# Down-projection tiles of a mixture of experts issued from ScalarE's queue instead of SyncE's

**Profiler page.** How to read it: one execution, slowest core, us unless ns; L and a number is a source line. 1 busy time by engine, 2 the same in 40 slices (tenths; PEclk the granted TensorE clock), 3 DMA queues, 4 the chain that set the end, 5 groups by cost and what they waited for, 6 DMA issues and landing times.

```text
span 1236.1 us, 15292 instructions
## 1 busy us (share of the span) xinstructions
PE 1156.8 (94%) x5450; PEld 515.5 (42%) x5450; DVE 264.5 (21%) x676; ACT 182.1 (15%) x345; POOL 34.3 (3%) x53
## 2 busy tenths in 40 slices
PE   6998999889999989999989898999899989898997
PEld 5886887663333323333323232333233323233332
DVE  7965225132111111111101020211111111111111
ACT  2042352021111111111111110111111111011110
POOL 4121000000000000000000000000000000000000
PEclk9999999989999999999989898999999989899999
DMA  7745329958999999999999999999999999999994
GB/s 176 208 133 73 103 68 316 352 175 311 400 415 415 416 416 415 415 416 415 415 416 415 415 415 393 418 416 416 415 416 415 415 415 416 415 416 415 415 414 178
DMA packets 121225, 435.83 MB, mean 353 GB/s; under 512 B 22896, under 2 KB 43424, under 8 KB 96608
## 3 DMA queue, kind: packets, MB, share of 16 engines
q1 hardware_dynamic: 120528, 433.65, 90.0%
q0 software_dynamic: 672, 1.86, 0.5%
HBM read 432.72 MB, written 1.57 MB: 351 GB/s over the span
## 4 chain that ended last, share of the span: by engine, by line
PE 58%; SPq 19%; DMA 18%; issue 2%; DVE 2%; ACT 1%; DVEq 0%; ACTq 0%
DMA arena<-in_b_up 17%; PE bank L908 17%; PE bank L939 15%; SPq L310 11%; PE bank L588 5%; PE bank L608 5%; SPq L304 4%; PE bank L562 3%; PE bank L804 3%; PE bank L832 2%; SPq L418 2%; SPq L379 2%; PE bank L858 1%; PE bank L873 1%; PE bank L776 1%
## 5 line engine op out<-in xcount | busy, mean ns | idle before, releaser
L908 PE MATMUL bank<-arena 128*64 128x512 f32 x2048 | 444.9, 592 | 0.0
L908 PEld LDWEIGHTS bank<-arena 128*64 128x64 f32 x2048 | 146.0, 137 | 293.0 <-issue 293.0
L939 PE MATMUL bank<-arena 128*64 128x512 f32 x1024 | 253.4, 652 | 0.8 <-ACT arena L1156 0.8
L1550 DVE TENSOR_SCALAR arena<-bank 128x256 f32<-128x256 f32 x64 | 26.9, 420 | 728.8 <-PE bank L908 728.8
L939 PEld LDWEIGHTS bank<-arena 128*64 128x64 f32 x1024 | 76.8, 150 | 156.1 <-issue 156.1
L562 PE MATMUL bank<-arena 128*128 128x128 f32 (+1 forms) x450 | 80.6, 306 | 18.3 <-DVE arena L1195 9.0
L562 PEld LDWEIGHTS bank<-arena 128*128 128x128 f32 (+1 forms) x450 | 53.0, 152 | 100.9 <-issue 86.5
L1149 ACT ACTIVATE arena<-arena 128x512 f32<-128x512 f32 x32 | 20.2, 632 | 466.7 <-DVE arena L1551 466.7
L804 PE MATMUL bank<-arena 1*64 1x512 f32 x256 | 39.7, 692 | 43.3 <-DMA arena<-in_b_up 43.2
L858 PE MATMUL bank<-arena 128*64 128x512 f32 x256 | 63.4, 617 | 1.3 <-DVE arena L1532 1.3
L873 PE MATMUL bank<-arena 64*128 64x512 f32 x256 | 63.6, 615 | 0.7 <-ACT arena L1161 0.7
(11 more groups left out here) (280 smaller groups left out, 584.7 us busy)
## 6 DMA issues: line engine op xcount, KB each, us to landing
arena<-in_w_up SPq DMA_DIRECT2D x192, 1024.0 KB, 17.1
arena<-in_w_down SPq DMA_DIRECT2D x128, 1024.0 KB, 19.4
arena<-in_w_up SPq DMA_DIRECT2D x128, 512.0 KB, 18.1
arena<-in_w_in SPq DMA_DIRECT2D x16, 1024.0 KB, 6.1
arena<-in_w_out SPq DMA_DIRECT2D x4, 1024.0 KB, 9.3
arena<-in_w_proj_ssm SPq DMA_DIRECT2D x8, 256.0 KB, 9.4
arena<-in_w_proj_att SPq DMA_DIRECT2D x2, 1024.0 KB, 11.6
arena<-in_x SPq DMA_DIRECT2D x2, 512.0 KB, 3.9
```

Of the source, the lines that this page charges most:

```text
L908: last = pe.matmul(B[n][64 * h:64 * h + 64, :], xg[:, k, :], up_w[parity][k][h][:, 512 * n:512 * n + 512], start=False, stop=(k == order[- ...
L939: last = pe.matmul(B[3][64 * n:64 * n + 64, :], actT[:, k % 4, k // 4, :], dn_w[parity][k // 2][:, k % 2, 512 * n:512 * n + 512], start=(k ...
```

**Timings so far.**

- time, median of 3: 1237.31 us (1235.37 to 1238.95)
- profiled execution: 1237.82 us, span 1236.1 us
- busy: PE, DVE, ACT, POOL: 1156.8, 264.5, 182.1, 34.3 us
- HBM read: 432.72 MB, 351 GB/s over the span
- weight transfers on SP's queue: up 192 of 1 MiB and 128 of 0.5 MiB; down 128 of 1 MiB
- from issue to landing, median: up 17.1 us (1 MiB), down 19.4 us
- PE's idle time ahead of L804, put down to the bias transfer: 43.2 us
- lowest DMA rates near the turn, 2 us slices from 764 us: 203, 320, 381 GB/s

**Reference program.**

```python
def expert_block(args):                     # rows of the tokens that chose expert e
    xb, e = args
    hup = xb @ w_up[e] + b_up[e]            # w_up[e]: 1024 x 2048
    glu = jnp.minimum(hup[:, 0::2], SWIGLU_LIMIT)
    lin = jnp.clip(hup[:, 1::2], -SWIGLU_LIMIT, SWIGLU_LIMIT)
    act = glu * jax.nn.sigmoid(SWIGLU_ALPHA * glu) * (lin + 1.0)
    return act @ w_down[e] + b_down[e]      # w_down[e]: 1024 x 1024
...
out = jnp.zeros_like(xf).at[row_tok].add(ys * row_w[:, None].astype(ys.dtype))
```

**Change tried.** The four down transfers of a block leave SyncE's program and are issued by ScalarE, on ScalarE's own queue. They go out right behind ScalarE's copy of the down products of the block two before, which used the same buffers. SyncE keeps bias and up tiles, in their old order. ScalarE's loop is unrolled by two, since the buffers alternate, and it reads the experts' numbers from the table. `load_dn` stays in SyncE's program for blocks 0 and 1 alone.

```diff
@@ SyncE
-            def load_downs(b, e, parity):
-
-                for j in range(KT // 2):
-                    sp.wait_ge(s["dn_used"], 4 * b - 8 + j + 1)
-                    load_dn(b, e, parity, j)
...
             load_ahead(2, 2, 0)
-            load_downs(2, 2, 0)
...
                 load_up(b, this, 0)
                 load_ahead(b + 1, after, 1)
-                load_downs(b + 1, after, 1)
                 load_up(b + 1, after_up, 1)
                 load_ahead(b + 2, later, 0)
-                load_downs(b + 2, later, 0)
...
                 load_up(b, this, 1)
-                load_downs(b, this, 1)
                 load_ahead(b + 1, after, 0)
                 load_up(b + 1, after_up, 0)
-                load_downs(b + 1, after, 0)
                 load_ahead(b + 2, later, 1)
             last = expert_of(last_b)
             load_up(last_b, last, 1)
-            load_downs(last_b, last, 1)
@@ ScalarE
                 act.wait_ge(s["dn_used"], 4 * b + 4)
                 act.activation(y_s, B[3][:, :], ACT.Copy).then_inc(s["ysb"], 1)
 
+            def load_downs(b, e, parity):
+
+                act.wait_ge(s["dn_used"], 4 * b - 4)
+                for j in range(KT // 2):
+                    act.dma_start(dn_w[parity][j],
+                                  w_dn[bass.ds(e, 1), 2 * P * j:2 * P * (j + 1), :]
+                                  .rearrange("o (k p) n -> p (o k) n", p=P)).then_inc(dn_in[parity][j], 16)
+
+            def expert_of(b):
+                return act.value_load(table_row[0:1, bass.ds(3 * b, 1)], min_val=0, max_val=E - 1)
+
...
             expert_block(0)
+            load_downs(2, 2, 0)
...
-            with act.Fori(1, last_b) as b:
+            with act.Fori(1, last_b - 2, 2) as b:
+                after, later = expert_of(b + 2), expert_of(b + 3)
                 expert_block(b)
+                load_downs(b + 2, after, 1)
+                expert_block(b + 1)
+                load_downs(b + 3, later, 0)
+            expert_block(last_b - 2)
+            load_downs(last_b, expert_of(last_b), 1)
+            expert_block(last_b - 1)
             expert_block(last_b, last_block=True)
```

**Effect.** Change in run time: +0.92%.

The changed kernel takes 1249.34 us (median of 4 runs, 1247.33 to 1251.24) against 1238.13 us before (median of 4, 1235.37 to 1239.97): ratio 1.0092, 95% interval 1.0067 to 1.0118. It is slower by about 11 us. The profiled execution took 1247.33 us, 2.0 us under the median; its span is 1245.5 us, 9.4 us more than before.

The account below looks back on a forecast made before the run. Transfers were taken to bound the kernel, at 30.2 us a block. The last-but-one up phase ending at about 1194 us plus about 47.5 us of TensorE work gave 1241; less 3 us, about 1238.5 us, range 1225 to 1249.

Parts of the forecast that it names:

- the transfers set the pace, and the bytes and the rate stay: Steady stretches: transfers, not TensorE, set the pace; 12.58 MB a block at 415 to 416 GB/s, 30.2 us, unchanged.
- the end gets longer since up tiles land last: End of the kernel: down tiles come a block earlier, up tiles land last; 1241 us, 4 to 5 us more than before.
- the bytes still to come at the end of the last-but-one up phase: Near the end: some 8 to 10 MB, 22 to 24 us, still to come, placing that moment at about 1194 us.
- the rest of the block: Behind the last-but-one up phase: 15.3 us, part of about 47.5 us of TensorE work with 13.76 and 18.5 us.
- some 3 us would be won at two places: Start and turn of the order: some 1 us gained at the start, about 2 us from the dip at the turn.
- the waits for the bias would mostly go: TensorE's 43.2 us of bias waits should mostly go as bias passes down tiles, with waits for up tiles in their place.
- ScalarE's issuing costs nothing: ScalarE's issues fall in the up phase, where it has nothing else to do for 13.76 us, and should cost nothing.
- expected nothing else between 330 and 1190 us: Middle of the kernel: no gain between 330 and 1190 us beyond the dip at the turn, about 2 us.

**Why the prediction was wrong.**

The main cause is the order in which the weights arrive. From block 17 on (the turn), the kernel before loads a block's down tiles behind its up tiles; the change lets them go out a block and more ahead of use to the end. TensorE thereby lost a lead of about one block's down tiles, and had more work left when the last weights arrived. When it had finished the up tiles of the last-but-one block (its up phase), 7.15 MB were still to come, against 12.02 MB before. Two runs show that this order is the cause. The kernel before, on its one queue, took 1250.35 us instead of 1241.30 us when only its down tiles behind block 16 were put ahead of the bias and up tiles. And the changed kernel, with the down tiles of block 2 and from block 17 on put back into SyncE's queue in the old order, took 1239.21 us beside the same 1241.30 us, with the other 14 blocks still on ScalarE's queue; block 2 put back alone had left it at 1.0075 times the kernel before.

The forecast was 1238.5 us, with a range from 1225 to 1249 us; 1249.34 us lies just above it. Point by point:

- Right: the transfers set the pace, and the bytes and the rate stay. The rate of the steady stretches was 415 to 416 GB/s in both kernels. The Trainium skill, "DMA: Bandwidth & Descriptors", section "Issuing engines are not separate DMA queues", says that transfers started by several engines run on the same 16 DMA engines, and that starting them on several engines saves only the time it takes to issue them. The trace agrees: 416 GB/s with one queue, 416 with two at 480 to 640 us.
- Right in mechanism, wrong in size: that the end gets longer since up tiles land last, by 4 to 5 us. The step that failed is the bytes still to come at the end of the last-but-one up phase. They were put at 8 to 10 MB, 22 to 24 us (at 415 GB/s 8 MB are 19.3 us, so that the sum used the upper end), which placed that moment at 1194 us. They were 7.15 MB, 17.2 us, and it lay at 1199.9 us: taken back from the 1217 us at which the forecast let the weights end, 17.2 us give 1199.8. Behind it TensorE had 45.6 us of work instead of 47.5, since the rest of the block took 13.4 us and not 15.3.
- Against the kernel before, that moment lies 12.8 us later (1199.9 against 1187.1 us): 4.87 MB (11.7 us) more had been taken in, and the transfers were about 1 us behind. 3.4 us come back after it (45.6 us instead of 49.0), since before TensorE waited there 1.65 us for the last block's bias, and behind that wait its down products took 8.42 us instead of 7.02. 12.8 - 3.4 = 9.4 us, the difference of the spans.
- Wrong: that some 3 us would be won at two places where the transfers had paused, at the start and at the turn. The pause at the turn closed (1.5 us), but a new one opened at 300 to 320 us, since block 2's down tiles wait for all of block 0's products and their copy, no longer for one tile each. It cost 4.2 us there and 2.7 us over 250 to 400 us, so that the transfers lost about 1 us instead of winning 3. With these tiles back on SyncE's queue the rate there rose from 316 to 397 GB/s; the time, 1249.29 us beside 1240.36 us for the kernel before, does not show what that is worth.
- Wrong: that the waits for the bias would mostly go. The bias still stands behind up tiles, which now share the transfers with a second queue; where TensorE waited for it, it took 22 to 26 us to land, against 10 to 14 us before, and the waits rose from 43.2 to 50.5 us. That these waits are not what made the kernel slower was shown: with the bias on ScalarE's queue they were zero, 75.5 us of waits for up tiles came in their place, and the kernel still took 1247.44 us beside 1240.36 us of the kernel before.
- Right: ScalarE's issuing costs nothing that can be measured. Four issues took 2.00 us at 1187 us, in an up phase of 13.7 us, and with 14 blocks issued by ScalarE the kernel was as fast as before (1239.21 us beside 1241.30 us).

Together this accounts for the miss. To the 1238.5 us, 5.9 us come for the later end of the last-but-one up phase and 3 us for the gain that did not come, and 1.9 us go for the shorter rest of the block: 1245.5 us, the span. The sum of the forecast was one of spans and was given as a time, which was 1.8 us more in this run; the median of the four runs lies another 2.0 us higher.

The place where the loss is made could have been read from the kernel before: its source changes the order at block 16, and its timeline has four blocks of 27.1 us from there on, where the transfers need 30.2 us for a block. The prediction saw this place only as a pause in the transfers of 2 us to be won, expected nothing else between 330 and 1190 us, and counted the end by itself.

What stays open: whether an order with the down tiles late can be had over ScalarE's queue. Issued one block later there, they came too late: 32.8 us of waits for down tiles, 1248.19 us. An issue between the two points was not tried.

**What to carry to other kernels.**

What the second queue changed here, with the transfers saturated, was the order in which bytes arrive. So write down for the last pieces of work what is needed last, and see that those bytes are the last to land. One queue can lose that order too, when its program issues early what is needed late: that alone cost 9 us here. On two queues that share the rate, down tiles issued early took the place of more urgent bytes, and down tiles issued one block later arrived too late. A wait that ends every block of a saturated loop need not be worth its length: take it away and see whether it comes back at the next tile, as most of it did here.

**What the runs showed that was not expected.**

With both queues filled, they share almost evenly. The changed kernel's two queues from 1188 to 1198 us, q1 SyncE's and q10 ScalarE's (packets, MB, share of the 16 engines):

```profile
q1 hardware_dynamic: 493, 2.24, 55.3%
q10 hardware_dynamic: 487, 1.90, 47.5%
```

So the down tiles, issued while many up tiles were waiting, did not queue up behind them: they took nearly half of the rate. The Trainium skill, "DMA: Bandwidth & Descriptors", section "Queues, rings and completion order", says that each DMA engine takes turns between the queues it has work for, packet by packet. 493 and 487 packets agree with that; in which order single packets went, no run here shows.

With the bias moved to ScalarE's queue, TensorE's granted clock changed as well. Its busy time by stretch:

```profile
480.00:640.00 160.00, 145.39 (x688) 47.82 (x686) 18.66 (x50) 17.51 (x31) 0.00 (x0) 1.00 1.02 416
960.00:1120.00 160.00, 145.45 (x692) 47.95 (x694) 19.59 (x54) 18.09 (x33) 0.00 (x0) 1.00 1.02 416
```

The mean granted clock of these stretches is 1.00, the level of 2.4 GHz, where the changed kernel has 0.95, a mean over both levels (1.2 and 2.4 GHz): behind a wait of 4.51 us that ended at 1174.90 us its eight bias products took 1.98 us, and 1.02 us at 1204.64 us, where they had not waited. Without the waits for the bias the longest wait for weights is 1.9 us. The rate of the transfers is the same 416 GB/s and they set the pace; whether the higher clock has a part in the 4 us by which this kernel's ratio (1.0058) lies under that of the changed one (1.0092) is not shown.
